# First blocks, new-token stages, weight loads and output rows rearranged in an eight-core encoder layer

## The chip, the cores and the metric

The kernel runs on all 8 NeuronCores of one Trainium2 chip. Each core works on two of the 16 prompt streams and two of the 16 streams with new tokens, and no core waits for another. The metric is the device time of the slowest core in microseconds (us). The profile shows one execution, on the slowest of its cores.

## The reference

One layer of a streaming encoder: an RMSNorm, one wide input projection, two branches that run beside each other, a gated merge, an output projection and a residual add.

```python
h = rms_norm(x, norm_g)
mq, mk, mv, mo, mz, mi, mf, aq, ak, av, az, gm, ga = split(h @ w_in + b_in)
q, k = split(silu(causal_conv(concat(mq, mk), conv_buf, conv_w, conv_b)))
h_m, C, n, m = mlstm(q, k, mv, mi, mf, C0, n0, m0)
h_m = sigmoid(mo) * rms_norm(h_m, m_head_g)
h_a = band_attention(rms_norm(aq), rms_norm(ak), av, rel_bias)
u_m = (h_m * silu(mz)) @ w_bm
u_a = (h_a * silu(az)) @ w_ba
y = x + (sigmoid(gm) * u_m + sigmoid(ga) * u_a) @ w_out
```

Model width 1024; mLSTM 4 heads of 128, attention 8 heads of 64; the convolution has 4 taps. Prompts have 2048 tokens from an empty state. New tokens (16 a stream) start from a state that is read in (C, n, m, the last conv rows, and a cache of K and V). The states, the last conv rows and the last K and V rows are outputs too.

## The kernel before, in words

**Tiles.** A core's two prompts are cut into 8 tiles of 512 tokens (0 to 7); the 32 new tokens of its two streams form one small tile, `SM`, whose groups run beside those of tile 0 with the same weights.

**Groups.** `group_list` (L63) writes the order of TensorE's groups out by hand, each of 8 matmuls into one of three PSUM banks `pA`: `fm` are projections with features on the partitions (L647), `tm` those with tokens on the partitions (mv and av, L659), `gb` the branch projections (L836), `go` the output projection (L851). In the pairs, a group of one kind alternates with one of another. Tile 0 begins with mq, mk, mo and mz alone, then aq with mv and ak with av; then az, ga0, mq and mk of tile 1 and gm0. In later tiles wout0 of tile i-1 alternates with mq of tile i+1, and wout1 with mk.

**Light steps.** `plan` (L182) puts all other steps between the groups, at fractional positions: x loads and norms (`xl`, `xa`, `xb`), gates (`gt`, `sc`, `gc`), the steps behind each projection (`fv`, `ft`, `fu`), mLSTM and attention steps. The result is one list, `ORDER`; every engine's program walks it in order and does its part of each step, with semaphores between (`at`, `tick`, `turn`). So a step's place in the list fixes what stands behind it on each engine.

**Weights.** 17 pieces, each of 4 chunks of 256 KB in bf16, pass through a ring of 12 chunk slots (`ring`). At its first use a piece is loaded by POOL's DMA from `w_all` with a cast (L1375), and SP stores it to `wscr` (L1526); later tiles reload it from `wscr` on SP's queue (L1520). The pieces mv, av, wout0 and wout1 are loaded whole (4 chunks at once), the others chunk by chunk, into the next place of the ring in cyclic order. A load is issued when the last users of all the chunks that it overwrites are done:

```python
        while q < len(loads) and all(pos[last_use[x]] <= i for x in need[q]):
            out.append(("wl", q)); q += 1
```

**x blocks.** A tile's x comes in 4 blocks of 128 tokens through two buffers `xin`: SP loads (L1553), ACT squares with a row sum (L895, into `xs`, which is overwritten after), POOL makes the factor `rsx` (L1446, L1449), DVE scales into `xs` (L1104), PE transposes (L629), DVE multiplies by the norm weights into `hT` (L1112). ACT's square of the next block waits until the transposes of this one have read `xs`. ACT's program starts with the DMAs of its constants (L861), then of the states C and n of the new tokens (L863, L865).

**Behind the projections.** mq and mk: ACT evicts twice (L940 to `zr`, L946 to `CA` with the last tap), DVE adds three taps (L1182), ACT takes tanh (L985), DVE makes the product (L1190). aq and ak: ACT squares (L952), PE sums over a head (L667), ACT makes the root (L990, L993), DVE scales (L1198, L1228). The new tokens' groups go through the same steps, one for each group of 128 features, with 32 columns.

**`stage`.** One buffer takes the bias tables at the start, the conv rows (L1245) and the K and V rows that are outputs (L1252, L1018); each user waits until the store of the one before has landed.

**Output rows.** For each `go` group SP reloads the residual row (L1505) one group ahead into one of three buffers `ybuf`, DVE adds the projection (L1357), SP waits for that and stores (L1595). SP's weight loads stand behind that wait in the list.

## Time and profile before

| | before |
|---|---|
| median of 3 runs | 1734.91 us (1730.11 to 1737.76) |
| the profiled execution | 1736.09 us |
| its span on the slowest core | 1734.5 us |
| spans of the 8 cores | 1694.1 to 1734.5 us |
| PE, DVE, ACT, POOL busy | 1367.6, 848.1, 812.4, 322.3 us |

The profiled execution's own time is the one that durations from the trace add up to. A row of the timeline gives start, length, engine, source line, operation and operands, then in brackets how long the engine stood idle before it and what released it. SPq, ACTq and POOLq are DMA issues. The tiles are told apart by the gate matmuls (L637), which come once a tile: tile 1's are at 350 us, then 581, 767, 953, 1128, 1308 and 1492. The first projection (L647) starts at 52, and aq of tile 0 at 154.

### The profile page before, as it was taken

How to read it: one execution, taken by the hardware profiler on the slowest of the kernel's cores; microseconds unless marked ns; L12 is line 12 of the kernel's file. 1: busy time of each engine (PE TensorE's matmuls, PEld its weight loads, DVE VectorE, ACT ScalarE, POOL GpSimd, SP SyncE). 2: the span in 40 equal slices, each digit the busy share in tenths (PEclk: the TensorE clock that was granted, in tenths of full speed). 3: DMA queues.
4: the chain of work that ended last, by engine and by line, in shares of the span. 5: the costliest groups of instructions: out<-in, count | busy, mean ns of one | idle time of the engine just before them, and what ended most of it. 6: DMA issues, size and time to landing. Idle time of an engine off the chain costs nothing.

```text
span 1734.5 us, 30017 instructions; the slowest of 8 cores (1694.1 to 1734.5 us)
## 1 busy us (share of the span) xinstructions
PE 1367.6 (79%) x8976; PEld 685.1 (39%) x8976; DVE 848.1 (49%) x1620; ACT 812.4 (47%) x1665; POOL 322.3 (19%) x509
## 2 busy tenths in 40 slices
PE   0557837797767899788986998799878987889857
PEld 0223314443433445444443444344434453434423
DVE  1453424653335744565456545663566455653422
ACT  1363524554433555455464545465545554455401
POOL 5110212113210112111221122112211131121211
PEclk9867968899988999899998999899989998999979
DMA  8375656337574255424725263526243634262274
GB/s 146 80 129 123 114 88 100 74 74 133 123 170 146 84 164 162 138 86 117 217 92 183 79 193 107 161 100 192 90 153 127 171 109 146 79 189 80 92 182 140
DMA packets 116727, 222.72 MB, mean 128 GB/s; under 512 B 24406, under 2 KB 29034, under 8 KB 111964
## 3 DMA queue, kind: packets, MB, share of 16 engines
q1 hardware_dynamic: 95076, 199.95, 39.7%
q0 software_dynamic: 18224, 20.20, 8.7%
q8 instruction: 79, 1.29, 0.3%
q10 hardware_dynamic: 3272, 0.65, 0.3%
q14 instruction: 76, 0.62, 0.1%
HBM read 200.78 MB, written 40.17 MB: 139 GB/s over the span
## 4 chain that ended last, share of the span: by engine, by line
PE 46%; DMA 15%; DVE 13%; issue 12%; ACT 9%; SPq 2%; ACTq 1%; POOL 1%; DVEq 1%; POOLq 0%
PE ps_pA L647 22%; DMA wscr<-sb_ring 6%; PE ps_pA L659 5%; PE ps_pA L851 4%; DMA sb_ring<-wscr 4%; DVE sb_CA L1182 4%; PE ps_pA L836 4%; PE ps_pS L760 2%; PE ps_pXA L776 1%; ACT sb_CA L946 1%; DVE sb_aqT L1228 1%; SPq L1520 1%; DMA sb_ybuf<-x_p 1%; ACT sb_TH L985 1%; PE ps_pT L629 1%
## 5 line engine op out<-in xcount | busy, mean ns | idle before, releaser
L647 PE MATMUL ps_pA<-sb_hT,sb_ring 128*128 128x512 bf16 x2816 | 711.4, 400 | 13.4 <-DMA sb_ring<-wscr 5.2
L647 PEld LDWEIGHTS ps_pA<-sb_hT,sb_ring 128*128 128x128 bf16 x2816 | 272.2, 102 | 323.2 <-issue 78.3
L1052 ACT ACTIVATE sb_PT<-ps_pS 128x512 bf16<-128x512 f32 x280 | 167.5, 598 | 142.9 <-PE ps_pS L760 141.5
L851 PE MATMUL ps_pA<-sb_ring,sb_mixT 128*128 128x512 bf16 x512 | 134.7, 413 | 56.4 <-DMA sb_ring<-wscr 53.2
L978 ACT ACTIVATE sb_thg<-ps_pA,sb_bfm_h 128x512 bf16<-128x512 f32 x128 | 88.2, 689 | 172.3 <-PE ps_pA L647 131.8
L1182 DVE SCALAR_TENSOR_TENSOR sb_CA<-sb_zr,sb_cw,sb_CA 128x512 f32<-128x512 bf16 x192 | 146.0, 761 | 14.6 <-DVE sb_CA L1182 0.9
L760 PE MATMUL ps_pS<-sb_aqT,sb_KTr 128*128 128x128 bf16 x1120 | 112.2, 224 | 44.8 <-ACT sb_PT L1052 42.5
L1488 POOL TENSOR_TENSOR sb_mixT<-sb_scr 128x512 bf16<-128x512 f32 x64 | 90.1, 1408 | 300.6 <-DVE sb_scr L1350 280.2
L1350 DVE SCALAR_TENSOR_TENSOR sb_scr<-sb_thg,ps_pA 128x512 f32<-128x512 bf16 x128 | 85.4, 684 | 102.0 <-PE ps_pA L836 86.1
L659 PE MATMUL ps_pA<-sb_ring,sb_hT 128*128 128x512 bf16 x512 | 129.0, 398 | 6.5 <-DVE sb_QR L1198 4.3
L760 PEld LDWEIGHTS ps_pS<-sb_aqT,sb_KTr 128*128 128x128 bf16 x1120 | 79.4, 100 | 100.6 <-issue 73.5
L940 ACT ACTIVATE sb_zr<-ps_pA,sb_bfm 128x512 bf16<-128x512 f32 x64 | 44.2, 690 | 145.4 <-PE ps_pA L647 86.1
L1104 DVE TENSOR_SCALAR sb_xs<-sb_xin,sb_rsx 128x1024 bf16<-128x1024 f32 (+1 forms) x34 | 26.8, 789 | 157.2 <-POOL sb_rsx L1449 157.2
L1357 DVE SCALAR_TENSOR_TENSOR sb_ybuf<-ps_pA,sb_ybuf 128x512 f32<-128x512 f32 x68 | 46.7, 686 | 106.4 <-PE ps_pA L851 80.0
L851 PEld LDWEIGHTS ps_pA<-sb_ring,sb_mixT 128*128 128x128 bf16 x512 | 50.6, 104 | 114.1 <-issue 73.3
L964 ACT ACTIVATE sb_TH<-ps_pA,sb_bfm_h 128x512 bf16<-128x512 f32 x72 | 46.3, 643 | 102.7 <-PE ps_pA L647 99.7
L1454 POOL TENSOR_TENSOR sb_rho<-sb_wcol,sb_mhalf 128x4 f32<-128x4 f32 (+1 forms) x34 | 37.2, 1095 | 294.4 <-DVE sb_wcol L1275 294.3
L1198 DVE TENSOR_SCALAR sb_QR<-ps_pA,sb_bfm 128x512 bf16<-128x512 f32 (+1 forms) x72 | 49.8, 692 | 82.5 <-ACT sb_qsq L952 82.2
L1190 DVE SCALAR_TENSOR_TENSOR sb_qkT<-sb_TH,sb_CA 128x512 bf16<-128x512 bf16 x64 | 46.0, 719 | 77.7 <-ACT sb_TH L985 77.7
L629 PE MATMUL ps_pT<-sb_identb,sb_xs 128*128 128x128 bf16 (+1 forms) x272 | 22.2, 229 | 68.8 <-DVE sb_xs L1104 44.0
L776 PE MATMUL ps_pXA<-sb_Vr,sb_PT 128*128 128x65 bf16 x1120 | 46.1, 196 | 38.3 <-POOL sb_PT L1461 16.9
L659 PEld LDWEIGHTS ps_pA<-sb_ring,sb_hT 128*128 128x128 bf16 x512 | 49.5, 101 | 64.7 <-issue 18.4
(230 smaller groups left out, 1959.4 us busy)
## 6 DMA issues: line engine op xcount, KB each, us to landing
sb_ring<-wscr SPq DMA_DIRECT2D x364, 256.0 KB, 6.2
sb_ring<-wscr SPq DMA_DIRECT2D x28, 1024.0 KB, 5.9
sb_xin<-x_p SPq DMA_DIRECT2D x32, 512.0 KB, 5.8
sb_ybuf<-x_p SPq DMA_DIRECT2D x64, 256.0 KB, 3.9
y_p<-sb_ybuf SPq DMA_DIRECT2D x64, 256.0 KB, 2.5
sb_ring<-w_all POOLq DMA_DIRECT2D x52, 256.0 KB, 9.8
wscr<-sb_ring SPq DMA_DIRECT2D x52, 256.0 KB, 5.9
sb_ring<-w_all POOLq DMA_DIRECT2D x4, 1024.0 KB, 9.6
```

Of the source, the lines that this page charges most:

```text
L647: i = pe.matmul(pA[b][:, 0:NT], lhsT=wv[:, kc, :], rhs=hTv[p][:, kc, 0:NT], start=(kc == 0), stop=(kc == 7))
L659: pe.matmul(pA[b][0:n, :], lhsT=hTv[p][:, kc, c0:c0 + n], rhs=wv[:, kc, :], start=(kc == 0), stop=False)
L760: i = pe.matmul(pS[:, i4 * 128:(i4 + 1) * 128], lhsT=KTv[:, slot, h // 2, kt * 128:(kt + 1) * 128], rhs=aqv[sm][:, h, c0:c0 + 128], start= ...
L776: i = pe.matmul(pXA[:, o0:o0 + 65], lhsT=PTv(nk)[:, h, jj, :], rhs=Vv[:, slot, kt, h, :], start=(jj == 0), stop=(jj == nk - 1))
L836: i = pe.matmul(pA[b][:, 0:NT], lhsT=wbp[:, m, cc, :], rhs=src[:, cc, 0:NT], start=(cc == 0), stop=(cc == 3))
L851: i = pe.matmul(pA[b][0:n, :], lhsT=mixv[sm][:, dc, c0:c0 + n], rhs=wov[:, dc, :], start=(dc == 0), stop=(dc == 7))
L978: act.activation(out=thgv[sm][:, toff, 0:NT], in_=pb[:, 0:NT], func=AF.Tanh, bias=bfm_h[:, ch:ch + 1], scale=0.5).then_inc(*tick("a_thg", ...
L1052: act.activation(out=PT[:, nb * 512:(nb + 1) * 512], in_=pS[:, :], func=AF.Exp, scale=0.125) \
L1182: dve.scalar_tensor_tensor(out=acc, in0=z, scalar=cw[:, ch * 4 + jt:ch * 4 + jt + 1], in1=acc, op0=ALU.mult, op1=ALU.add).then_inc(*tick(" ...
L1198: dve.tensor_scalar(out=QR[qr][:, 0:NT], in0=pA[b][:, 0:NT], scalar1=bfm[:, ch:ch + 1], scalar2=None, op0=ALU.add).then_inc(*tick("d_qr", ...
L1350: dve.scalar_tensor_tensor(out=scrv[sm][:, m, 0:NT], in0=thgv[sm][:, 4 * m + d4, 0:NT], scalar=1.0, in1=pA[b][:, 0:NT], op0=ALU.add, op1=A ...
L1488: pool.tensor_tensor(out=mixv[sm][:, dc, 0:NT], in0=scrv[sm][:, 0, 0:NT], in1=scrv[sm][:, 1, 0:NT], op=ALU.add) \
```

## The change

1. The order of tile 0: mq alternates with mo, mk with mz; az with mq of tile 1, ga0 with mk of tile 1. The groups are the same.
2. The first four x blocks are loaded at once, into `xin` (two), `scr` and `ybuf`. The squares of all come first (into `haT2`, which nothing uses yet), the scaled blocks go to two halves of `PT`. The x step is split into square (`xa`), scale (`xc`) and transposes (`xb`). POOL issues three weight chunks, waits for x block 2, then issues the rest. The loads of C and n move from ACT's queue to SP's, behind the scale of block 3. The memset of `mixT` is dropped, that of `aqT` moves to DVE.
3. The new tokens' steps behind mq/mk, aq, ak, mz and az are done once for all their features: 8 wider DVE operations for the taps, one tanh; one sum over heads and one root for aq and ak each. Their K rows leave through `scr`.
4. Every piece is loaded as 4 single chunks, into slots from a list of free slots: a slot is refilled by the next load as soon as its chunk's last use is done. Groups that read a whole piece wait for its chunks one at a time.
5. Residual rows and output rows go to ACT's queue: at each `go` step ACT stores the row before (behind DVE's add of it) and reloads the row after (behind the store of the row three before). There are 136 such transfers, 16 in a prompt tile.
6. The steps `ft` and `fu` of aq and ak come half a group later, the attention steps half a group later; `stage` has two halves with an order of their own. Some semaphores are merged.

```diff
-    pair("mq", 0, None, 0)
-    pair("mk", 0, None, 0)
-    pair("mo", 0, None, 0)
-    pair("mz", 0, None, 0)
+    pair("mq", 0, "mo", 0)
+    pair("mk", 0, "mz", 0)
     for i in range(NP):
...
+        if i == 0:
+            pair("az", 0, "mq", 1)
+            pair("ga0", 0, "mk", 1)
+            pair("gm0", 0, None, 0)
+            continue
...
+            light += [(-3, (k, 0, j)) for k in ("xl", "xa") for j in range(4)] + [(-3, (k, 0, j)) for j in range(4) for k in ("xc", "xb")]
...
-                    light += [(k + 1, ("fv", i, name, c4)), (k + 1.6, ("ft", i, name, c4)), (k + 3.2, ("fu", i, name, c4))]
+                    light += [(k + 1, ("fv", i, name, c4)), (k + 2.1, ("ft", i, name, c4)), (k + 3.6, ("fu", i, name, c4))]
...
-        light += stretched(a_marks(T), at[("tm", i, "av", 3)] + (2.7 if i else 3), at[("fm", i + 1, "aq", 0)] + 0.9 if i + 1 < NP else end - 1.8)
+        light += stretched(a_marks(T), at[("tm", i, "av", 3)] + (3.2 if i else 6), at[("fm", i + 1, "aq", 0)] + 0.9 if i + 1 < NP else end - 1.8)
...
+    light += [(at[("fm", 0, "mk", 3)] + 1.5, ("ft", SM, "mk", 3)), (at[("fm", 0, "mk", 3)] + 3, ("fu", SM, "mk", 3))]
...
-        while q < len(loads) and all(pos[last_use[x]] <= i for x in need[q]):
-            out.append(("wl", q)); q += 1
+    free, holder, place, need = list(range(NCHUNK)), {}, [], []
+    out = []
+    for s in [None] + raw:
+        if s is not None:
+            out.append(s)
+            for q in LN.get(s, ()):
+                if last_use[q] == s:
+                    free.append(place[q])
+        while free and len(place) < len(loads):
+            w = free.pop(0)
+            out.append(("wl", len(place)))
+            need.append(holder.get(w))
+            holder[w] = len(place)
+            place.append(w)
...
+        def xin_of(n):
+
+            return xinv[:, n % 2, :] if n not in (2, 3) else (scr[:, :], ybuf[:, 0:1024])[n - 2]
...
+            def reload(y):
...
+                if y >= 3:
+                    W.wait_ge(*at(f"s_y{y % 3}", y - 3))
...
+                act.dma_start(out=ybv[0:su["n"], y % 3, :], in_=x[su["b"], su["t0"]:su["t0"] + su["n"], eh * 512:(eh + 1) * 512]) \
+                    .then_inc(*tick(f"l_y{y % 3}", y, 16))
+
+            def store(y):
...
+                W.wait_ge(*at("d_y", y))
+                act.dma_start(out=(y_s if small(t) else y_p)[su["b"], su["t0"]:su["t0"] + su["n"], eh * 512:(eh + 1) * 512],
+                              in_=ybv[0:su["n"], y % 3, :]).then_inc(*tick(f"s_y{y % 3}", y, 16))
...
+                elif kind == "go":
+                    y = YN[key]
+                    if y == 0:
+                        reload(0)
+                    else:
+                        store(y - 1)
+                    if y + 1 < len(YK):
+                        reload(y + 1)
...
+                    dve.tensor_tensor(out=CAs, in0=zsv[:, :, :, 0:16], in1=tap(0), op=ALU.mult).then_inc(*tick("d_tap", (key, 0)))
...
+                        elif q == 3:
+                            W.wait_ge(*at("l_x2", (0, 2)))
...
-                        pool.memset(mixT[:], 0.0)
-                        pool.memset(aqT[:], 0.0)
...
+                        W.wait_ge(*at("d_xs", (0, 3)))
+                        sp.dma_start(out=Cfs[g][:, :, 0:128], in_=st_C[g].rearrange("h k v -> k h v")).then_inc(*tick("l_sC", (g, "C"), 16))
...
-                elif kind == "go":
-                    y = YN[key]
-                    if y == 0:
-                        reload(0)
-                        reload(1)
-                    elif y + 1 < len(YK):
-                        reload(y + 1)
-                    su, eh = T.subs[s[2] % T.nsub], s[2] // T.nsub
-                    W.wait_ge(*at("d_y", y))
-                    sp.dma_start(out=(y_s if sm else y_p)[su["b"], su["t0"]:su["t0"] + su["n"], eh * 512:(eh + 1) * 512],
-                                 in_=ybv[0:su["n"], y % 3, :]).then_inc(*tick(f"s_y{y % 3}", y, 16))
```

## Rows read from the trace of the kernel before

**Rows 1.** Page, busy us (share of the span) and instructions of each engine
```profile
PE 1367.6 (79%) x8976; PEld 685.1 (39%) x8976; DVE 848.1 (49%) x1620; ACT 812.4 (47%) x1665; POOL 322.3 (19%) x509
```

**Rows 2.** Table by stage: stretch, length, busy us of each engine, granted clock, DMA share, GB/s
```profile
52.00:154.00 102.00, 61.40 (x341) 27.90 (x341) 47.51 (x112) 48.82 (x125) 12.18 (x32) 0.75 0.54 99
154.00:228.00 74.00, 62.01 (x334) 25.85 (x334) 30.33 (x69) 35.72 (x90) 15.33 (x25) 0.87 0.63 110
228.00:350.00 122.00, 73.54 (x680) 42.87 (x678) 54.81 (x115) 48.48 (x108) 21.24 (x40) 0.80 0.50 89
...
767.00:953.00 186.00, 159.77 (x1065) 80.88 (x1064) 100.69 (x180) 99.60 (x193) 31.17 (x53) 0.94 0.47 142
```

**Rows 3.** PE's waits, whole run: us in total, times, longest us
```profile
PE ps_pA L851 <- DMA sb_ring<-wscr: 53.2, 6, 13.0
PE ps_pT L629 <- DVE sb_xs L1104: 44.0, 6, 26.0
...
PE ps_pA L647 <- ACT sb_CA L946: 20.7, 7, 5.6
PE ps_pT L629 <- DVE sb_stage L1252: 20.5, 1, 20.5
```

**Rows 4.** Timeline of the start: start us, length us, engine, line, operation
```profile
4.45 2.11 ACTq L861 DMA_DIRECT2D sb_gqk<-gqk  x1
...
15.17 6.21 ACTq L865 DMA_DIRECT2D sb_ybuf<-st_n  x1
...
22.77 1.06 ACT L895 ACTIVATE sb_xs<-sb_xin 128x1024 bf16<-128x1024 f32 x1
...
25.12 0.75 DVE L1104 TENSOR_SCALAR sb_xs<-sb_xin,sb_rsx 128x1024 bf16<-128x1024 f32 x1 [4.70 <-POOL sb_rsx L1449]
...
26.02 1.01 PE L629 MATMUL ps_pT<-sb_identb,sb_xs 128*128 128x128 bf16 x8 [26.02 <-DVE sb_xs L1104]
...
27.14 1.23 DVE L1112 TENSOR_TENSOR sb_hT<-ps_pT,sb_gx 128x1024 bf16<-128x1024 bf16 x1 [1.26 <-PE ps_pT L629]
...
52.24 3.59 PE L647 MATMUL ps_pA<-sb_hT,sb_ring 128*128 128x512 bf16 x8
```

**Rows 5.** Timeline of ACT, two conv groups of tile 0
```profile
72.55 0.69 ACT L940 ACTIVATE sb_zr<-ps_pA,sb_bfm 128x512 bf16<-128x512 f32 x1 [2.96 <-DVE sb_qkT L1190]
...
79.38 0.69 ACT L940 ACTIVATE sb_zr<-ps_pA,sb_bfm 128x512 bf16<-128x512 f32 x1 [2.96 <-DVE sb_qkT L1190]
```

**Rows 6.** PE's waits, 154 to 228
```profile
PE ps_pXA L667 <- ACT sb_qsq L952: 9.2, 8, 1.9
```

**Rows 7.** Timeline of SP, 226 to 260
```profile
253.52 5.26 SPq L1575 DMA_DIRECT2D k_s<-sb_stage  x2
```

**Rows 8.** Chain that ended last, tile 1: start us, us, what
```profile
541.40 8.59 DMA sb_ybuf<-x_s
```

**Rows 9.** PE's waits, 767 to 953
```profile
PE ps_pS L760 <- ACT sb_PT L1052: 5.8, 7, 2.4
PE ps_pXA L667 <- ACT sb_qsq L952: 4.0, 3, 1.8
```

**Rows 10.** Timeline around the second half of the output projection, tiles 4 and 7
```profile
912.95 0.34 SPq L1595 DMA_DIRECT2D y_p<-sb_ybuf  x1
...
913.55 5.61 SPq L1520 DMA_DIRECT2D sb_ring<-wscr  x9
...
920.16 3.57 PE L851 MATMUL ps_pA<-sb_ring,sb_mixT 128*128 128x512 bf16 x8 [8.09 <-DMA sb_ring<-wscr]
...
926.81 1.89 PE L851 MATMUL ps_pA<-sb_ring,sb_mixT 128*128 128x512 bf16 x8
...
1661.69 5.50 PE L851 MATMUL ps_pA<-sb_ring,sb_mixT 128*128 128x512 bf16 x16 [13.01 <-DMA sb_ring<-wscr]
```

**Rows 11.** Page, DMA issues: count, KB each, median us from issue to landing
```profile
sb_ring<-wscr SPq DMA_DIRECT2D x364, 256.0 KB, 6.2
sb_ring<-wscr SPq DMA_DIRECT2D x28, 1024.0 KB, 5.9
```

More of the change, by code:

```diff
@@ L267, in plan, with loads_of @@
-    LN = {s: load_no(s) for s in raw if s[0] in ("fm", "tm", "gb", "go")}
+        whole = name in TM or name[:4] == "wout"
+        for c in range(4) if whole else (s[3],):
+            if (s[1], name, c) not in load_of:
+                load_of[(s[1], name, c)] = len(loads)
+                loads.append((PIDX[name], c))
+    def loads_of(s):
+        t, name = 0 if s[1] == SM else s[1], piece_of(s)
+        return [load_of[(t, name, c)] for c in (range(4) if name in TM or name[:4] == "wout" else (s[3],))]
@@ L268, in plan @@
+    LN = {s: loads_of(s) for s in raw if s[0] in ("fm", "tm", "gb", "go")}
     last_use = {}
     for s in raw:
-        if s in LN:
-            last_use[LN[s]] = s
-    place, holder, need, w = [], [None] * NCHUNK, [], 0
-    for q, (g, c, n, t) in enumerate(loads):
-        if w + n > NCHUNK:
-            w = 0
-        place.append(w)
-        need.append(sorted({holder[x] for x in range(w, w + n) if holder[x] is not None}))
-        for x in range(w, w + n):
-            holder[x] = q
-        w = (w + n) % NCHUNK
@@ L281, in plan @@
-    pos = {s: i for i, s in enumerate(raw)}
-    out, q = [], 0
-    while q < len(loads) and not need[q]:
-        out.append(("wl", q)); q += 1
-    for i, s in enumerate(raw):
-        out.append(s)
-        while q < len(loads) and all(pos[last_use[x]] <= i for x in need[q]):
-            out.append(("wl", q)); q += 1
+        for q in LN.get(s, ()):
+            last_use[q] = s
+    free, holder, place, need = list(range(NCHUNK)), {}, [], []
[3 more added lines that the diff above has]
+            out.append(s)
+            for q in LN.get(s, ()):
+                if last_use[q] == s:
[6 more added lines that the diff above has]
+            place.append(w)
@@ L289, in plan @@
     first = {}
-    for k, (g, c, n, t) in enumerate(loads):
-        first.setdefault((g, c), k)
+    for k, piece in enumerate(loads):
+        first.setdefault(piece, k)
     bank, n = {}, 0
@@ L307, in numbered @@
 def numbered(test):
-    line = [s[1:] for s in ORDER if test(s)]
+    line = [s[1:] for s in ORDER if len(s) > 2 and test(s)]
     return {k: i for i, k in enumerate(line)}, line
@@ L324 @@
 for _s in ORDER:
-    if _s in LOADNO and FIRST[LOADS[LOADNO[_s]][0:2]] == LOADNO[_s] and LOADNO[_s] not in FIRST_USE.values():
-        FIRST_USE[_s] = LOADNO[_s]
+    for _q in LOADNO.get(_s, ()):
+        if FIRST[LOADS[_q]] == _q and not any(_q in v for v in FIRST_USE.values()):
+            FIRST_USE.setdefault(_s, []).append(_q)
 HT_END = {t: [s for s in ORDER if s[0] in ("fm", "tm") and s[1] == t][-1] for t in range(9)}
@@ L980, in scalar_program @@
                 elif kind == "fu" and s[2][0] == "m":
[L981 removed]
+                    if sm:
+                        W.wait_ge(*at("d_tap", (key, 7)))
+                        act.activation(out=THs, in_=scr[:, 0:256], func=AF.Tanh, scale=0.5).then_inc(*tick("a_th", key))
+                        continue
+                    th, ca = THN[key] % 2, ZN[key] % 3
                     W.wait_ge(*at("d_tap", (key, 2)))
@@ L1065, in scalar_program @@
                             .then_inc(*tick("a_Ps", (t, j, hg), ends=[("S", (s, hg))]))
+            store(len(YK) - 1)
         def vector_program(dve):
             W = Waits(dve)
+            dve.memset(aqT[:], 0.0)
+            dve.memset(aqs, 0.0).then_inc(*tick("d_set", "zeros"))
             W.wait_ge(*C.total("l_const"))
@@ L1541, in sync_program @@
                 if kind == "x0":
-                    turn("stage", s)
+                    turn("st0", s); turn("st1", s)
                     for g in range(2):
                         sp.dma_start(out=stage[3 * g:3 * g + 3, :], in_=st_conv[g]).then_inc(*tick("l_sconv", g, 16))
+                    for g in range(2):
+                        W.wait_ge(*at("d_xs", (0, 3)))
+                        sp.dma_start(out=Cfs[g][:, :, 0:128], in_=st_C[g].rearrange("h k v -> k h v")).then_inc(*tick("l_sC", (g, "C"), 16))
+                        with nc.allow_non_contiguous_dma("one column"):
+                            sp.dma_start(out=Cfs[g][:, :, 128:129], in_=st_n[g].rearrange("h (k o) -> k h o", o=1)) \
+                                .then_inc(*tick("l_sC", (g, "n"), 16))
                     for g in range(2):
```

472 lines of the change are left out of this document (254 added, 218 removed).

## The prediction

> **What bounds the kernel now.** I read the page first: PE is busy 79% of the span, DVE, ACT and POOL half of it or less [rows 1], so the time is PE's work plus PE's gaps. The table by stage says where the gaps are [rows 2]. The tile from 767 to 953, a late one, has PE busy 159.8 of 186 us at granted clock 0.94. In tile 0 (52 to 350) PE is busy 61.4 of 102, 62.0 of 74 and 73.5 of 122, and at 0.75 to 0.87, so that part of the busy time is matmuls at the lower level (1.2 GHz). The list of PE's waits names the gaps [rows 3]: L851, the second half of the output projection, waits 53.2 us in six waits for a weight reload; the transposes of x wait 44.0; the mq/mk groups wait 20.7, in seven waits, for ACT's evictions; one transpose waits 20.5 for the buffer `stage`. These are the places that the change touches.
>
> **The change part by part.** The sum is made against the profiled execution, 1736.1 us (span 1734.5 and 1.6 around it); the median shown is 1.2 lower.
>
> *Start, now 52.2 us to the first projection* [rows 4]. ACT squares no x block before 22.8, because behind its constants it issues st_C and st_n, which end at 21.4; its constants end about a microsecond behind gqk's issue, near 7.6. The blocks then go one by one: the scale of DVE (0.75), eight transposes (1.01), the eviction (1.23), and the next square only after that. With four buffers the squares can run from about 9, behind a table load, to about 15 (four at 1.06 and a short read-out each). What stays serial is DVE and PE: 0.75+1.01+1.23 plus two handovers, about 3.3 a block, 13 for four; then the two new-token blocks, 5. POOL's wait for x block 2 and nine weight issues stand ahead of its rsx; nine issues take SP 5.61 [rows 10], of which I leave 2 uncovered. 15+2+13+5 = 35, so **-16.5**. Bounds: -10 if the loads of 2 MB of x and three chunks are late by 6; -22 if the chain overlaps better. The state loads, four transfers, go to SP behind the fourth scale; behind them stand only the first stores of weights, and their reader, the new tokens' recurrence, comes stages later. The memset of aqT goes to DVE, which is idle then; that of mixT drops out. Both cost nothing while DVE waits for x; uncovered, one memset would be 3.5.
>
> *mq to mz, 102 us* [rows 2, 3, 5]. A group with its new tokens comes every 6.8 us (72.55 to 79.38 on ACT): ACT waits 2.96 for DVE's product, PE 20.7/7 = 2.96 for ACT's eviction: a ring of handovers, not work. The change takes out of it the new tokens' three taps, tanh and product of every group (later eight wider ones for all), and puts an mo or mz group between two conv groups. What is then left is the busiest engine: ACT 48.8, DVE 47.5, PE 16 groups of 1.89 [rows 10] and the new tokens' small ones, some 36 at the full clock (2.4 GHz). I take 65, **-37**. The bounds are 82 (-20: the ring stays, a third shorter) and 44 (-58: DMA work, 0.54 of 102 = 55, less the chunks moved into the start).
>
> *aq, ak, 74 us* [rows 2, 6]. L667 waits 9.2 us here for the squares, eight times, behind the prompt's and the new tokens' groups alike; the new tokens' eight norm matmuls become two and the prompt's come half a group later. The waits go, and some 3 us of work at the lower clock: **-12**, bounds -5 and -18.
>
> *az to gm0, 122 us* [rows 2, 3, 7]. The 20.5 stall goes: k_s waited on `stage`, whose store SP issues at 253.5 behind two weight stores' landings. k_s now leaves from scr, and stage has two halves. mq1 and mk1, alone before, run between az and ga0. **-32**; bounds -20 (the stall alone) and -45 (PE's 73.5 at the clock of a late tile).
>
> *Tile 1* [rows 8]. SP still stores each first-used chunk and reloads behind its landing. I credit the end of the wout1 wait (about 8) and a third of the 8.59 us in which the chain stands for a residual row behind weight loads: **-11**, bounds 0 and -20.
>
> *Tiles 2 to 6* [rows 9, 10]. wout1 is fetched as one 1 MB piece into a place that only the last group of wout0 frees, so the load is issued after it and PE stands 8.1 us; the eight matmuls behind it take 3.57 in place of 1.89, the lower clock (1.2 GHz), and some 0.4 is lost after them. As single chunks each slot is refilled when its own chunk is done, 11 ahead. With 2 of the 4.0 us of waits on the squares and 1 of the 5.8 on the exponentials, for the later steps, that is 13 a tile. Against it ACT's new issues: 16 transfers at SP's 0.34 = 5.4 a tile, beside matmuls of 1.89 a group and ACT at 99.6 of 186 [rows 2]; I charge 1.6. 11.5 x 5 = 58; a fifth goes to waits that come next (PE for the exponentials): **-47**. Bounds -25 and -75 (the 8.1 alone, two fifths given back; 15 a tile, all of the waits on the squares among it). *Tile 7*: its wait is 13.0 [rows 10]: **-11**, bounds -5 and -18.
>
> A new wait stands on ACT: ahead of each store it waits for DVE's residual add of the group before, and ahead of each reload for the landing of an older store. Behind it queue the evictions of mq and mk, and so PE. The add is done about when the next output group begins, so I price the wait at nothing and keep the case where it isn't for the rivals.
>
> Sum: -16.5-37-12-32-11-47-11 = -166.5, so **1570**. All bounds on one side give 1651 and 1480.
>
> Smaller transfers: a 256 KB load lands in 6.2 us, a 1 MB load in 5.9 [rows 11], and nine issues take 5.61 [rows 10], so four single chunks in flight cost 3 x 0.62 = 1.9 us of SP, which has idle time, and no landing time on PE's path. The Trainium skill ("DMA: Bandwidth & Descriptors", Bandwidth) says that transfers should be batched to at least 1 MiB for three quarters of the peak rate; this speaks against the change, and by it the sum would be that of the fourth rival.
>
> The y move: the late row of tile 1 was issued behind weight loads [rows 8]. I count no gain beyond the third of it, 3, in tile 1's term. The Trainium skill ("DMA: Bandwidth & Descriptors", Issuing engines are not separate DMA queues) says that another issuing engine saves the issue time alone; by it that third goes, and the sum is 1573.
>
> **The rivals.**
> *DMA sets the pace of tile 0.* From rows 2, its three stages hold 0.54 x 102 + 0.63 x 74 + 0.50 x 122 = 163 us of DMA work; my 65+62+90 = 217 asks a share of 0.75. If no more than 0.63 can be had, 163/0.63 = 258, +41: **1611**. For it: no stage in rows 2 shows more, and each chunk passes twice (load, store). Against: the one wait for weights in rows 3 is of L851, which runs behind tile 0. Chance 0.20.
> *ACT pays for y rows.* 136 transfers; at 0.34 uncovered each +46: **1616**; at 0.9 +122: **1692**. Chance 0.12.
> *Slower.* The same place at a higher price: an issue holds ACT longer than SP, as at gqk (2.11) or st_n (6.21) [rows 4], and PE waits for the evictions behind it. The mechanism decides from 166.5/136 = 1.22 us a transfer; at 2.11 it is +287: **1857**. Against: SP issues the same rows at 0.34 beside many weight loads [rows 10]. Chance 0.05.
> *Single chunks gain nothing.* Each 256 KB transfer would take as long as a 1 MB one in sequence, 4 x 6.2 against 5.9, and the stalls of rows 10 would stay: 1570+47+11 = **1628**. Against: the nine issues of rows 10, and landings no longer than the large one's [rows 11]. [...] Chance 0.03.
> *Better.* Tile 0 near its low bounds and little given back: **1520**. Chance 0.08.
>
> **How the numbers follow.** My forecast has 0.52, at 1570. The range 1505 to 1645 takes in the forecast with its own bounds (not all missing on one side), DMA, the lower part of ACT's price, the single chunks and the better case; left out are the upper part of ACT's price, the slower case and the tails, about 0.18. About 0.5% (8.7 us) is what a measurement of this kernel can tell from no change. Slower by more: 0.05, that rival; within: 0.02, between it and ACT's price; faster: 0.93.
>
> **What would show it.** Right: the first projection at about 36 us; gates of tile 1 at about 253 in place of 350; no wait of L629 on stage; L851 without a weight wait near 8 us; late tiles some 9 us shorter at a clock above 0.94; y rows on ACT's queue at 0.3 to 0.5 each. Wrong: waits of PE on ACT's evictions (L647 on ACT) that grow beside ACT's transfers; tile 0 with waits of PE on loads from w_all, and a DMA share at 0.63 in it; a wait on weights that only moved from L851 to L647 or L659; late tiles as long as before, with the time in waits of L760 on the exponentials.

## The result, and the profile after

The changed kernel takes 1644.5 us (median of four runs, 1637.8 to 1657.1), 1734.9 before on the same chip: a ratio of 0.949, interval 0.942 to 0.957, from undisturbed runs alone, as all times and ratios below. The profiled execution took 1646.4 (span 1644.5), 89.7 less than the profiled one before. The forecast was 166.5 less.

Where the time went is read from a table by stage of the changed kernel, cut where the first projection, aq and the gates of the tiles start, and one group behind the start of az (207; 228 in rows 2). Columns as in [rows 2].

```profile
41.00:113.00 72.00, 47.02 (x302) 23.29 (x300) 32.89 (x63) 43.90 (x107) 15.13 (x38) 0.82 1.02 145
113.00:207.00 94.00, 65.18 (x359) 27.26 (x360) 41.45 (x84) 39.34 (x86) 16.32 (x24) 0.84 0.57 110
207.00:327.00 120.00, 79.45 (x656) 46.09 (x656) 50.22 (x105) 45.93 (x103) 22.56 (x39) 0.79 0.43 80
327.00:544.00 217.00, 176.53 (x1245) 90.24 (x1242) 105.44 (x202) 100.69 (x207) 51.70 (x86) 0.91 0.59 142
719.00:891.00 172.00, 158.89 (x1078) 81.78 (x1077) 103.36 (x178) 99.86 (x194) 31.42 (x53) 0.97 0.56 153
1409.00:1644.00 235.00, 189.65 (x1206) 95.07 (x1204) 97.41 (x189) 89.52 (x181) 40.99 (x39) 0.93 0.47 128
```

Set beside the stages of before, of which rows 2 hold four:

| stretch | before | after | measured | predicted | measured, medians of the 8 cores |
|---|---|---|---|---|---|
| to the first projection | 52.2 | 40.8 | -11.4 | -16.5 | -14.0 |
| mq to mz | 102 | 72 | -30 | -37 | -32.4 |
| aq, ak | 74 | 94 | **+20** | -12 | **+15.3** |
| az to gm0 | 122 | 120 | **-2** | -32 | **-3.0** |
| tile 1 | 231.3 | 216.6 | -14.7 | -11 | **+0.2** |
| tiles 2 to 6 | 911.2 | 865.0 | -46.2 | -47 | -41.6 |
| tile 7 | 242.0 | 235.7 | -6.3 | -11 | -10.6 |

The profile shows the slowest core, core 1 before and core 7 after. The last column takes each stage's median over the traces of all eight cores, before and after, and cuts az at its own first group (225.9 before and 199.6 after on the two profiled cores).

So the late tiles came out nearly as forecast, and of the 77 us that are missing, 62 lie in two stages of tile 0; by the medians tile 1 misses its 11 as well. In neither stage of tile 0 is PE's work the bound (65 of 94 us, 79 of 120).

The page shows the late tiles' gain: weights no longer hold PE. Line, reader, tile and form; busy us and mean ns; idle time before it and what ended most of it. L859 is L851 of [rows 3].

```profile
PE 1344.3 (82%) x8954; PEld 684.4 (42%) x8954; DVE 858.9 (52%) x1580; ACT 808.7 (49%) x1640; POOL 330.1 (20%) x519
...
L859 PE MATMUL ps_pA<-sb_ring,sb_mixT 128*128 128x512 bf16 x512 | 128.1, 398 | 2.4 <-POOL sb_mixT L1583 2.4
...
sb_ring<-wscr SPq DMA_DIRECT2D x476, 256.0 KB, 4.0
```

The 53.2 us of waits before L851 are 2.4 before L859, and none of it is a weight. A single chunk lands in 4.0 us, where the 1 MB load took 5.9 [rows 11].

**Tile 0, aq and ak.** POOL's waits from 40 to 330 (us in total, times, longest us) begin with one that had been 9.3 us in three waits in the same stages of before:

```profile
POOL sb_ring L1474 <- DMA wscr<-sb_ring: 116.8, 15, 17.1
```

L1474 is POOL's weight load: it waits until the store of the chunk that last stood in its slot has landed. POOL works in order, so what stands behind the load in its queue waits too. The timeline of all engines between 186 and 218 shows twice what that is; in brackets the idle time before an instruction and what ended it:

```profile
187.00 0.85 SPq L1604 DMA_DIRECT2D wscr<-sb_ring  x2
...
191.86 0.63 POOL L1474 DMA_DIRECT2D sb_ring<-w_all  x1 [17.07 <-DMA wscr<-sb_ring]
...
193.44 1.02 POOL L1549 TENSOR_TENSOR sb_rho<-sb_wcol,sb_mhalf 16x4 f32<-16x4 f32 x1
...
194.56 0.74 DVE L1375 TENSOR_TENSOR sb_hm<-ps_pXM,sb_rho 16x256 bf16<-16x256 f32 x2 [0.24 <-POOL sb_rho L1549]
...
195.12 0.70 PE L749 MATMUL ps_pXM<-sb_vu,sb_ktok 16*128 16x129 bf16 x4 [8.34 <-DVE sb_hm L1375]
...
214.41 0.53 POOL L1474 DMA_DIRECT2D sb_ring<-w_all  x1 [12.97 <-DMA wscr<-sb_ring]
...
215.19 0.53 POOL L1528 MEMSET sb_C_f<- 128x516 f32 x1
...
215.81 0.63 ACT L1068 ACTIVATE sb_Cdec_b<-sb_C_f 128x516 bf16<-128x516 f32 x1 [4.14 <-POOL sb_C_f L1528]
216.35 0.58 ACT L1072 ACTIVATE sb_ktok<-ps_pT 128x512 bf16<-128x512 bf16 x1
...
217.07 0.58 PE L795 MATMUL ps_pT<-sb_identb,sb_haT 128*128 128x128 bf16 x4 [4.54 <-ACT sb_ktok L1072]
```

SP issues the store at 187.00, POOL's load gets away at 191.86, then a 1-us factor (rho), then DVE, then PE, which has stood for 8.34 us. None of these instructions is long; PE waits for an engine that is 20% busy, because that engine waits for a store that SP issued late. SP in its turn waits for slots that PE has to free (97.5 us in 14 waits from 40 to 330).

**Tile 0, az to gm0.** The stall of 20.5 us on `stage` before a transpose of x is gone, as forecast. In its place stand many small waits. DVE's list of waits, 40 to 330, begins with:

```profile
DVE sb_qkT L1258 <- ACT sb_TH L1017: 58.5, 16, 6.7
```

One round of it, from the timeline of all engines:

```profile
271.94 0.69 ACT L964 ACTIVATE sb_zr<-ps_pA,sb_bfm 128x512 bf16<-128x512 f32 x1 [1.30 <-PE ps_pA L654]
...
272.53 0.77 ACT L972 ACTIVATE sb_CA<-ps_pA,sb_cwb,sb_cw 128x512 f32<-128x512 f32 x1
...
273.19 0.63 ACT L1017 ACTIVATE sb_TH<-sb_CA 128x512 bf16<-128x512 f32 x1
...
273.92 0.69 DVE L1258 SCALAR_TENSOR_TENSOR sb_qkT<-sb_TH,sb_CA 128x512 bf16<-128x512 bf16 x1 [4.06 <-ACT sb_TH L1017]
274.53 2.45 DVE L1250 SCALAR_TENSOR_TENSOR sb_CA<-sb_zr,sb_cw,sb_CA 128x512 f32<-128x512 bf16 x3
276.90 0.42 DVE L1411 COPY sb_KTr<-ps_pT 128x512 bf16<-128x512 bf16 x1
...
277.47 0.59 PE L833 MATMUL ps_pT<-sb_identb,sb_ha 128*128 128x128 bf16 x4 [5.57 <-DVE sb_KTr L1411]
```

The tanh at 273.19 belongs to an older conv group; its input was ready long before. But in ACT's queue it stands behind the evictions of the newest group (271.94, 272.53), and those wait for PE. DVE's product waits 4.06 for the tanh; behind the product stand the taps and a copy that PE's transpose needs; PE waits 5.57 for the copy. A ring again: PE, ACT, DVE, PE. A line of the diff that neither the lines shown above nor the prediction's sum has makes it: for tiles 0 and 1 the change drops the shorter distances of a conv group's taps (ft) and of its tanh and product (fu) behind its projection, in groups, and gives them those of the late tiles.

```diff
-                elif i < 2:
-                    light += [(k + 1.2, ("ft", i, name, c4)), (k + 2.7, ("fu", i, name, c4))]
                 else:
                     light += [(k + 2, ("ft", i, name, c4)), (k + 4, ("fu", i, name, c4))]
```

**Tile 1.** Its -14.7 is luck: the core that was profiled before took 231.3 us for it, but the median of the eight cores is 217.3 before and 217.5 after. What the weight loads gave back was taken up by a new wait of PE, for the exponentials; its longest is 17.6 to 20.7 us on every core. PE's waits in tile 1, before and after:

```profile
PE ps_pS L760 <- ACT sb_PT L1052: 4.1, 3, 3.7
PE ps_pS L770 <- ACT sb_PT L1092: 26.7, 4, 17.6
```

Part of the chain that ended last there shows that ACT is not its source. It is tile 0's chain again: the store of a chunk, POOL's load behind it, POOL's small factor of the state `C_f`, and only then ACT and PE.

```profile
439.57 7.01 DMA wscr<-sb_ring
...
448.39 0.51 POOL sb_ring L1474
448.92 1.07 POOL sb_C_f L1530
...
453.43 0.58 PE ps_pS L770 x4
```

### The profile page after: what moved, and what is told of

Read it like the earlier page. It is cut to its first block, busy times and chain, and to the rows that moved or that the text cites. A ratio compares the mean times of both kernels' runs of the same rounds, so it can differ in the third digit from the quotient of the medians.

```text
span 1644.5 us, 30183 instructions; the slowest of 8 cores (1616.5 to 1644.5 us)
## 1 busy us (share of the span) xinstructions
PE 1344.3 (82%) x8954; PEld 684.4 (42%) x8954; DVE 858.9 (52%) x1580; ACT 808.7 (49%) x1640; POOL 330.1 (20%) x519
## 4 chain that ended last, share of the span: by engine, by line
PE 52%; issue 11%; DVE 11%; DMA 11%; ACT 10%; ACTq 2%; POOL 1%; SPq 1%; DVEq 1%; POOLq 0%
PE ps_pA L654 27%; DMA wscr<-sb_ring 5%; PE ps_pA L846 4%; DVE sb_CA L1250 4%; PE ps_pA L666 4%; PE ps_pA L859 3%; PE ps_pS L770 3%; DMA sb_ybuf<-x_p 2%; DMA y_p<-sb_ybuf 2%; PE ps_pXA L786 1%; ACT sb_TH L1017 1%; ACT sb_PT L1092 1%; DMA sb_relc<-relb_c 1%; PE ps_pA L644 1%; SPq L1599 1%
## 5 line engine op out<-in xcount | busy, mean ns | idle before, releaser
L654 PE MATMUL ps_pA<-sb_hT,sb_ring 128*128 128x512 bf16 x2816 | 702.9, 397 | 14.3 <-ACT sb_QR L1000 5.3
L654 PEld LDWEIGHTS ps_pA<-sb_hT,sb_ring 128*128 128x128 bf16 x2816 | 267.6, 101 | 319.2 <-issue 76.4
L770 PE MATMUL ps_pS<-sb_aqT,sb_KTr 128*128 128x128 bf16 x1120 | 111.7, 224 | 72.9 <-ACT sb_PT L1092 70.8
L1583 POOL TENSOR_TENSOR sb_mixT<-sb_scr 128x512 bf16<-128x512 f32 x64 | 86.5, 1352 | 279.3 <-DVE sb_scr L1447 257.6
L859 PE MATMUL ps_pA<-sb_ring,sb_mixT 128*128 128x512 bf16 x512 | 128.1, 398 | 2.4 <-POOL sb_mixT L1583 2.4
L666 PE MATMUL ps_pA<-sb_ring,sb_hT 128*128 128x512 bf16 x512 | 125.5, 389 | 0.1
L1258 DVE SCALAR_TENSOR_TENSOR sb_qkT<-sb_TH,sb_CA 128x512 bf16<-128x512 bf16 x64 | 47.0, 734 | 118.3 <-ACT sb_TH L1017 118.3
L978 ACT ACTIVATE sb_qsq<-ps_pA,sb_bfm 128x512 bf16<-128x512 f32 x64 | 44.0, 687 | 90.8 <-PE ps_pA L654 90.6
L1474 POOL DMA_DIRECT2D sb_ring<-w_all x68 | 37.9, 565 | 190.1 <-DMA wscr<-sb_ring 144.9
L859 PEld LDWEIGHTS ps_pA<-sb_ring,sb_mixT 128*128 128x128 bf16 x512 | 49.5, 101 | 56.5 <-issue 11.2
L1404 DVE TENSOR_TENSOR sb_PT<-sb_PT,sb_EBM 128x1024 bf16<-128x1024 bf16 (+1 forms) x64 | 49.4, 771 | 42.0 <-ACT sb_PT L1092 42.0
L1267 DVE TENSOR_SCALAR sb_QR<-ps_pA,sb_bfm 128x512 bf16<-128x512 f32 x64 | 47.6, 744 | 45.1 <-ACT sb_qsq L978 43.0
```

What stands on the lines that cost most here:

```text
L654: i = pe.matmul(pA[b][:, 0:NT], lhsT=wv[:, kc, :], rhs=hTv[p][:, kc, 0:NT], start=(kc == 0), stop=(kc == 7))
L666: pe.matmul(pA[b][0:n, :], lhsT=hTv[p][:, kc, c0:c0 + n], rhs=v3(chunk(q), 2)[:, kc % 2, :], start=(kc == 0), stop=False)
L770: i = pe.matmul(pS[:, i4 * 128:(i4 + 1) * 128], lhsT=KTv[:, slot, h // 2, kt * 128:(kt + 1) * 128], rhs=aqv[sm][:, h, c0:c0 + 128], start= ...
L859: i = pe.matmul(pA[b][0:n, :], lhsT=mixv[sm][:, dc, c0:c0 + n], rhs=v3(chunk(q), 2)[:, dc % 2, :], start=(dc == 0), stop=(dc == 7))
L1267: dve.tensor_scalar(out=qr, in0=pA[b][:, 0:NT], scalar1=bfm[:, ch:ch + 1], scalar2=None, op0=ALU.add).then_inc(*tick("d_qr", key, ends=[(f ...
L1404: dve.tensor_tensor(out=PTv(nk)[:, hs, lo:hi, :], in0=PTv(nk)[:, hs, lo:hi, :], in1=EBMv[:, hs, e0:e0 + hi - lo, :], op=ALU.mult).then_inc ...
```

## The experiments

In versions with early stores line numbers are 4 higher (L1262 is L1258, L1478 is L1474). "Gate" is the start of tile 1 by the gate's matmul: 350.0 before, 327.3 in the changed kernel.

**Stores issued five groups earlier.** SP's list gets each store of a weight chunk ahead of five groups' reloads and their waits for PE.

```diff
+_G = [s for s in ORDER if s[0] in ("fm", "tm", "gb", "go") and s[1] != SM]
+_F, FIRST_USE = FIRST_USE, {}
+for _s, _v in _F.items():
+    FIRST_USE.setdefault(_G[max(_G.index(_s) - 5, 0)], []).extend(_v)
```

> The changed kernel, with SP issuing each first store of a weight chunk five groups ahead of the chunk's first use instead of at it. Theory A (in tile 0, POOL's chunk loads wait for stores that stand late in SP's order, 116.8 us of wait between 40 and 330, and POOL's small steps behind them hold DVE, ACT and PE): POOL's wait on stores falls under 40 us there, the gate of tile 1 comes at 300 or earlier instead of 327, tile 1 gets shorter too, total near 1610. Theory B (handovers between PE, ACT and DVE pace tile 0 after its first stage): POOL's wait falls, but the gate of tile 1 stays within 8 us of 327, total 1635 to 1650. Theory C (the DMA engines pace tile 0): POOL's wait goes over to loads that land later, gate at 320 or later.

Measured: 1625.3, ratio 0.934 (0.928 to 0.939), gate at 316.0. In POOL's waits, 40 to 320, the store nearly drops out:

```profile
POOL sb_ring L1478 <- DMA wscr<-sb_ring: 10.6, 2, 7.3
```

aq and ak take 81.5 (94 in the changed kernel), tile 1 207 (217), az to gm0 still 119.6. The medians of the eight cores say the same: 74.7 for 84.7, 206.9 for 217.5, 124.8 for 124.3. So the late stores are a cause, of some 10 to 12 us in one stage and 10 in tile 1, and not the cause of the last stage.

**Rows of x and y back on SP's queue.** The functions `reload` and `store` move to SP's program, called at the same output groups.

```diff
-                act.dma_start(out=ybv[0:su["n"], y % 3, :], in_=x[...
+                sp.dma_start(out=ybv[0:su["n"], y % 3, :], in_=x[...
```

> The changed kernel with residual rows and output rows back on SP's queue, in the old sequence. If the move is worth nothing, as the prediction priced it in the late tiles: tiles 2 to 6 stay at 170 to 176 us, total 1640 to 1655. If ACT pays for the rows (0.34 us or more each of 136): faster by 20 to 46, near 1610. If SP's waits for the residual add held weight loads back: waits of PE on ring loads return, 3 to 8 us a tile, total 1665 to 1695.

Measured: 1641.5, ratio 0.943 (0.937 to 0.950), gate at 321.1. The move alone is worth nothing that can be told from the intervals, and ACT pays nothing that can be told for its 136 transfers.

**Weights in pieces and in cyclic places again**, with ready checks by chunk kept.

```diff
-        while free and len(place) < len(loads):
-            w = free.pop(0)
+        n = 4 if name in TM or name[:4] == "wout" else 1
+        if w + n > NCHUNK:
+            w = 0
```

> The changed kernel with the old plan of the ring: places in cyclic order, and the four chunks of mv, av, wout0 and wout1 issued only when all four places are free (still as four transfers of 256 KB). If the list of free slots is what ends the wait for wout1: PE waits about 8 us before the second half of the output projection in each tile again, tiles 2 to 6 at 180 to 186 us, total 1690 to 1710. If the wait went for another reason (the rows on ACT's queue, smaller transfers): tiles stay at 170 to 176, total 1640 to 1655. Tile 0, by theory A: POOL's wait on stores is shorter with the old plan, and the gate of tile 1 comes earlier than 327.

Measured: 1644.5, ratio 0.946 (0.938 to 0.954), gate at 322.2. The waits of L865 (L859) on weights come back, but as 13 short ones, 21.6 us in all, and POOL's waits on stores sink from 116.8 to 32.8: the list of free slots brought most of them, since it wants a slot back right behind its last matmul. With these waits aq and ak shrink to 75.7 and tile 1 to 207.4 by the medians of the eight cores, as with early stores: a second edit that points to the same cause. In the whole time the two about cancel.

**Both together.** The edits of the last two.

> The changed kernel with both undone at once: the old plan of the ring and the rows on SP's queue. If either of the two is enough to end the wait for wout1 (each undone alone left tiles 2 to 6 at 170 to 181 us): the wait of PE at the second half of the output projection is back at 6 to 9 us in each tile, tiles 2 to 6 at 180 to 186, total 1680 to 1700. If the lags ended it: tiles as with one undone, total 1640 to 1655.

Measured: 1681.6, ratio 0.972 (0.964 to 0.979). PE's waits, whole run:

```profile
PE ps_pA L865 <- DMA sb_ring<-wscr: 47.7, 11, 9.4
```

The stall of the late tiles is back, and tiles 2 to 6 take 901 us, against 865 in the changed kernel and 911 before. By the medians of the eight cores they take 892, against 866 and 907; with one of the two undone 860 (rows) and 870 (pieces). So that gain is real, but it has two keys: single chunks, or rows that don't queue with the weights; either opens the lock alone. With the other edit already made, each seems worth little or nothing. The 10 to 15 us of the gain that stay with both undone belong to other edits and were not traced to one.

**mq1 and mk1 unpaired**, behind az and ga0 as before, and their taps and tanh at the old distances.

```diff
-            pair("az", 0, "mq", 1)
-            pair("ga0", 0, "mk", 1)
+            pair("az", 0, None, 0)
+            pair("ga0", 0, None, 0)
+            pair("mq", 1, None, 0)
+            pair("mk", 1, None, 0)
...
+                elif i == 1:
+                    light += [(k + 1.2, ("ft", i, name, c4)), (k + 2.7, ("fu", i, name, c4))]
```

> The changed kernel with the second half of the order of tile 0 undone: az, ga0, then mq and mk of tile 1 alone, then gm0, with the old lags of tile 1's conv steps. As predicted (the pairs save about 10 us over groups alone): the gate of tile 1 comes at 337 or later, total 1655. Theory B (each conv group pays one ring of handovers whoever stands beside it, and attention fills the rest): within 5 us of 327. If the pairs cost time in this stage: 315 or earlier, total 1630.

Measured: gate at 315.4, 12 earlier, and tile 1 223 long, 7 more; the runs go from 1623 to 1646 (ratio 0.939, 0.930 to 0.948). As it changed two things, it doesn't tell pairing from distance. The next one changes the distance alone.

**tanh and product half a group earlier**, in tiles 0 and 1, first alone and then with early stores:

```diff
-                    light += [(k + 2, ("ft", i, name, c4)), (k + 4, ("fu", i, name, c4))]
+                    light += [(k + 2, ("ft", i, name, c4)), (k + (3.5 if i < 2 else 4), ("fu", i, name, c4))]
```

At 3.5 the tanh stands ahead of the evictions of the group four further on, not after them.

> The changed kernel with only the tanh and product of mq and mk of tiles 0 and 1 half a group earlier, stores as in the changed kernel. If late stores and late tanh are two separate causes: the stage from az to gm0 (120 us) falls to about 96 as it did with early stores, aq and ak stay at 90 or more because POOL still waits 100 us or more for stores, total 1605 to 1618. If the earlier tanh only helps once the stores are early: total 1630 or more.

> Early stores, and the tanh and product of mq and mk of tiles 0 and 1 half a group earlier (3.5 groups behind their projection instead of 4), so that on ACT they stand ahead of the eviction of the conv group two behind, not after it. Theory B (the ring PE, ACT, DVE of each conv group paces the last stage of tile 0): DVE's wait for tanh, 58 us between 40 and 330, falls under 25, and the gate of tile 1 comes at 300 or earlier instead of 316; total near 1610. Theory D (the new tokens' attention paces that stage): gate within 5 us of 316, total within 6 of 1625.

Measured: alone, ratio 0.934 (0.923 to 0.945), gate at 286.4, 41 earlier, and a tile 1 of 228. With early stores 1590.1, ratio 0.919 (0.914 to 0.925), gate at 282.9, tile 1 206. Stages of the first, then of the second, and the second's wait of DVE for the tanh, 40 to 290:

```profile
39.60:100.60 61.00, 44.91 (x296) 22.50 (x300) 32.67 (x63) 44.21 (x108) 15.63 (x37) 0.87 1.20 172
100.60:190.00 89.40, 63.36 (x352) 26.90 (x358) 41.71 (x84) 38.61 (x85) 16.27 (x25) 0.84 0.63 123
190.00:286.30 96.30, 72.97 (x650) 43.73 (x660) 47.59 (x105) 46.52 (x105) 21.20 (x39) 0.84 0.55 98
```

```profile
38.80:106.70 67.90, 47.38 (x304) 23.94 (x304) 32.85 (x63) 44.45 (x108) 16.46 (x38) 0.81 1.23 172
106.70:187.10 80.40, 62.83 (x359) 26.61 (x359) 40.25 (x84) 38.78 (x85) 16.22 (x26) 0.88 0.63 124
187.10:282.90 95.80, 74.46 (x661) 43.71 (x662) 47.55 (x105) 46.38 (x105) 21.19 (x37) 0.84 0.60 95
```

```profile
DVE sb_qkT L1262 <- ACT sb_TH L1021: 29.7, 9, 8.0
```

From 120 us to 96 in both, with the pairing kept: half a group in an engine's order was worth 24 us in this stage, 20 by the medians of the eight cores (104.2 from 124.3). The first stage, which has the same steps of tile 0, gains too: 61 from 72, by the medians 62.4 from 71.6. There are two separate causes. Stores alone lower the ratio by 0.015, tanh alone by 0.016, both by 0.030: within the intervals they add up. With the tanh alone POOL still waits 80.7 us for stores in tile 0, and aq and ak keep their length (83.1 from 84.7 by the medians).

**tanh earlier in all tiles**: `k + 3.5` everywhere, with early stores.

> Early stores, and the tanh and product of mq and mk half a group earlier in all tiles. If the same ring costs time in late tiles (DVE waits for tanh 61 us there in all): tiles 2 to 6 fall from 171 to 166 to 169 each, total 1570 to 1582. If late tiles have the slack for it: within 5 us of 1590.

Measured: 1564.9, ratio 0.900 (0.893 to 0.907). Tiles 2 to 6 take 849, 17 less than without it there; DVE's waits for the tanh over the whole run are 42.3 us, from 118.3 in the changed kernel.

**The new tokens' attention over a longer stretch**, with early stores, then with the tanh as well (tiles 0 and 1, then all).

```diff
-    light += spread(a_units_s(S), at[("tm", 0, "av", 3)] + 2.3, at[("fm", 0, "gm0", 3)])
+    light += spread(a_units_s(S), at[("tm", 0, "av", 3)] + 2.3, at[("fm", 1, "aq", 3)])
```

> Early stores, and the new tokens' attention spread over 25 groups, up to aq of tile 1, instead of 18, up to the last gm0 group of tile 0. Theory D (its chain of transposes, copies and scores through one PSUM buffer paces the last stage of tile 0): the gate of tile 1 at 302 or earlier instead of 316, tile 1 longer by less than half of that, total 1612 to 1618. Theory B: gate within 5 us of 316, tile 1 up to 8 us longer, total 1625 to 1635.

> Early stores with both edits. If B and D each hold a part: the gains add, gate under 295, total near 1600. If only one holds: as the better one of the two alone, within 5 us.

> As the run before, with the new tokens' attention spread to aq of tile 1 too. Expected 4 us below the run before, as the spread gave 4 on top of the earlier tanh.

Measured: ratios 0.934, 0.916 and 0.894, each within the interval of the version without the spread. The gate comes earlier (299.5 for 316.0; 265.1 for 282.9), and tile 1 gets longer by about as much (219 for 207; 227 for 206). It moves work; a saving can't be told from the intervals.

**The start.** First with POOL's nine weight issues behind the factors for x, on top of the last version; then with DVE's constants (L1119 to L1131, their wait included) behind x block 3, on the changed kernel alone and on both.

```diff
-                        elif q == 3:
-                            W.wait_ge(*at("l_x2", (0, 2)))
...
+                        for q in ((), (3, 4), (5, 6), (7, 8, 9, 10, 11))[xn]:
```

```diff
-            W.wait_ge(*C.total("l_const"))
+            W.wait_ge(*C.total("l_gx"))
...
+                    if XN[key] == 3:
+                        constants()
```

> As the run before, with POOL's nine weight issues put behind its factors of the first x blocks, not ahead of them. If the issues (4.8 us) and the constants that land behind their loads (DVE waits for them until 20.8) hold the start: first projection at 34 to 36 us instead of 39 to 41, total 3 to 5 below the run before. If the later weight loads then hold the first projections: waits of PE on loads from w_all, first projection no earlier or total no lower.

> Edit: on the changed kernel alone, DVE works the small constants out (L1122 to L1131) behind x block 3 instead of ahead of block 0, and gx has a semaphore of its own. In the changed kernel's trace DVE stands until 20.84 us for the landing of relc, and the first scale begins at 21.80, while POOL has the first factor at 18.47. Theory A (the wait for the constants holds the start, and the weight issues stand right behind it): the first scale begins at about 18.6 and the first projection at 37.5 instead of 40.8; the time goes down by 3, which is less than three rounds can tell. Theory B (DVE's wait is covered by another): the first projection stays at 40 to 41.

> Edit: the version with early stores, tanh earlier in all tiles, the new tokens' attention spread, and POOL's nine weight issues behind the factors (1553.4, first projection at 40.7), and the constants behind x block 3. Theory A (two waits in a row: the constants until 21, and the weight issues until 17.5; only with both gone does the start come earlier): first scale at about 12.5, first projection at 31 to 34, and the time about 7 to 9 lower, about 1545. Theory B (a third wait, the landing of the state rows and of the new tokens' x, holds the first projection): it comes at 36 or later.

Measured, first projection: 40.7, 36.4 and 30.4 us (40.8 in the changed kernel). The changed kernel's timeline shows why the first edit gave nothing. The last constant is issued at 5.37 and lands 15 us later, behind the blocks of x and the first chunks, and DVE stands before it:

```profile
5.37 1.36 ACTq L869 DMA_DIRECT2D sb_relc<-relb_c  x1
...
8.12 1.06 ACT L922 ACTIVATE sb_haT<-sb_xin 128x1024 bf16<-128x1024 f32 x1
...
12.72 4.76 POOL L1474 DMA_DIRECT2D sb_ring<-w_all  x9 [3.91 <-DMA sb_scr<-x_p]
...
17.90 0.57 POOL L1544 TENSOR_TENSOR sb_rsx<-sb_rsx,sb_mhalf 128x1 f32<-128x1 f32 x1
...
20.84 0.19 DVE L1122 TENSOR_SCALAR sb_bfm_h<-sb_bfm 128x44 f32<-128x44 f32 x1 [15.11 <-DMA sb_relc<-relb_c]
...
21.80 0.75 DVE L1157 TENSOR_SCALAR sb_PT<-sb_xin,sb_rsx 128x1024 bf16<-128x1024 f32 x1
```

The first factor is there at 18.47, the first scale at 21.80. With the constants behind, the timeline of the version on the changed kernel has the scale right behind the factor:

```profile
16.88 0.75 DVE L1160 TENSOR_SCALAR sb_PT<-sb_xin,sb_rsx 128x1024 bf16<-128x1024 f32 x1 [11.14 <-POOL sb_rsx L1549]
...
36.41 3.59 PE L654 MATMUL ps_pA<-sb_hT,sb_ring 128*128 128x512 bf16 x8
```

So two waits lay in a row, and only without both is the start 10 us shorter. Yet none of it can be told at the end: 1640.6 on the changed kernel (0.946, 0.940 to 0.952), 1548.6 with all (0.895, 0.889 to 0.900) against 1553.4 without the constants' move (0.893, 0.884 to 0.902). In the last version the gate's first matmul in tile 0 comes at 57.8, at 59.4 without: most of the 10 us goes to a new wait. At the gate of tile 1 some 3 us are left by the medians of the eight cores (261.9 for 265.0). ACT's waits, 30 to 60:

```profile
ACT sb_stage L905 <- DMA sb_stage<-relb_t: 7.7, 1, 7.7
```

ACT stands at its exponentials of the table `relb_t`, and the evictions, and PE (8.1 us), behind it.

**Tile 1's x blocks from mq's third group on**, in place of mk's last: on early stores and tanh, and on all of the above.

```diff
-else at[("fm", 0, "mk", 3)],
+else at[("fm", 0, "mq", 2)],
```

> Edit: the kernel with early stores and tanh half a group earlier in tiles 0 and 1 (1590.1, gate of tile 1 at 282.9, third stage aq/ak 80.4 us with PE busy 62.8), and tile 1's four x blocks spread from mq's third group on instead of from mk's last. Theory A (the x blocks packed into the stage of aq and ak, by their squares on ACT, their scales on DVE and their transposes on PE, hold its groups up): that stage goes from 80 to 74 or less, the first stage grows by at most 3, and the gate of tile 1 comes at about 278. Theory B (the stage is held by its own handovers, norms and evictions, with PE busy 62 of it): the stage stays at 79 to 82 and the gate at 281 to 286.

> Edit: the one before, and tile 1's x blocks spread from mq's third group on. If the x blocks hold the stage of aq and ak, the gate of tile 1 comes 4 to 6 us earlier than in the one before, and the time with it; if not, gate and time are the same within 3 us.

Measured: 1596.3 (0.923, 0.917 to 0.929) and 1558.7 (0.898, 0.891 to 0.905), gates 8 and 17 us later. aq and ak take 82.9 with PE busy 62.4, near the 80.4 without the edit:

```profile
111.90:194.80 82.90, 62.41 (x351) 26.13 (x351) 38.61 (x82) 36.40 (x81) 14.79 (x22) 0.89 0.51 93
```

The x blocks do not hold that stage. They hold the one they came into: ACT waits 10.2 us there for a block of x to land, and PE 15.3 for the eviction behind it.

## Why the prediction was right and wrong

**Right: the late tiles.** -46.2 for -47 (-41.6 by the medians), with the mechanism that the prediction named: no weight wait before L859, granted clock 0.97 from 0.94, and most of it back when list and rows are both undone (36 of 46; 26 of 42 by the medians). The prediction put the cause in the chunks; the runs show that either half of the change is enough. The Trainium skill ("DMA: Bandwidth & Descriptors", Issuing engines are not separate DMA queues) says that another issuing engine saves only the issue time. With single chunks the runs agree (rows on SP 0.943, on ACT 0.949). With whole pieces they differ: 0.972 on SP, 0.946 on ACT, since an issue takes along the waits that stand ahead of it in its engine's order; the measurement decides.

**Right: the rivals that were put low.** ACT pays nothing that can be told for the rows. Single chunks cost no landing time: 4.0 us by the median, and no wait for a weight before L859. The Trainium skill's rule of at least 1 MiB for three quarters of the peak rate ("DMA: Bandwidth & Descriptors", Bandwidth) is about a rate; the core moved 135 GB/s on the mean. A lower rate is not yet a landing as late as a 1 MB load's, which the prediction's fourth rival took from it.

**Wrong: "az to gm0 -32".** The 20.5 stall did go. The step that failed is the move of the tanh to four groups, which was counted as free. It stands there behind evictions that wait for PE, and 24 us of the 30 that are missing came back with half a group (96 us; the prediction had 90); by the medians 20 of 29. The same step holds the 5 to 7 us by which "mq to mz -37" fell short: with the half group that stage takes 61 to 62, below the prediction's 65. The prediction's rule, to give a fifth of a gain to "waits that come next", was used for the late tiles and not for tile 0, where it was needed.

**Wrong: "aq, ak -12".** Two errors. A new wait: POOL's loads on SP's stores, 12 us by the run with early stores; the prediction gave ACT's new waits a rival and POOL's none. And a size: rows 2 have PE busy 62.0 of 74 in this stage, so 62 left no room for any wait. Without late stores it takes 81.5, or 80.4 with the tanh earlier as well and PE busy 62.8; the x blocks are not what fills the rest. Some 5 of the 32 us that are missing come from the cut, which puts az's first group into this stage. What is left over are the stage's handovers on norms, DVE's products and the new tokens' recurrence, read from the list of waits and not tried one by one.

**Right by luck: tile 1, -14.7 for -11.** By the medians it gained nothing (+0.2). Its two terms left out the same wait of POOL on SP's stores; with the stores early it takes 206.9 at the median, 10.4 less than before.

**Mis-sized: the start, -11.4 for -16.5.** The square began at 8.1, as forecast; DVE's wait for the constants was left out of the chain. With them behind, the first projection comes at 36.4, the prediction's 36. But its premise, that a shorter start is as much off the whole time, fell with the runs on the start: of 10 us some 3 were left at the gate of tile 1.

**Mis-sized on one core: tile 7, -6.3 for -11.** The weight wait of 13.0 [rows 10] is gone. By the medians tile 7 gains 10.6, and it takes 224.7 to 227.1 on the seven other cores; on the slowest core, with 235.7, the wait on ACT that the prediction priced at nothing, a reload behind the landing of an older store, takes some of it back. Timeline of the changed kernel, ACT's queue, DVE and PE:

```profile
1560.74 0.35 ACTq L888 DMA_DIRECT2D y_p<-sb_ybuf  x1
...
1573.69 0.33 ACTq L880 DMA_DIRECT2D sb_ybuf<-x_p  x1
...
1583.17 0.69 DVE L1454 SCALAR_TENSOR_TENSOR sb_ybuf<-ps_pA,sb_ybuf 128x512 f32<-128x512 f32 x1 [7.71 <-DMA sb_ybuf<-x_p]
1583.78 0.41 DVE L1432 TENSOR_TENSOR sb_haT<-ps_pT,sb_GAT 128x512 bf16<-128x512 bf16 x1
...
1584.34 0.58 PE L758 MATMUL ps_pT<-sb_identb,sb_hm 128*128 128x128 bf16 x4 [17.52 <-DVE sb_haT L1432]
```

By the chain of waits the store issued at 1560.74 lands 12.87 us later; only then is the reload issued, and it lands 9.4 later, and DVE's add, its next product and PE come behind. This was read from the trace; a fourth buffer for the rows wasn't tried.

**The DMA rival** had the right tile for the wrong reason. The share is 1.02 in the first stage, but that stage went down to 68 at a share of 1.23; the stages that missed had 0.57 and 0.43.

**At the range's edge:** 1644.5 lies half a us under the upper end, 1645, and 0.949 of 1734.9 is 1646.6, just above it. That it lies so near is no merit: the end stands there for the DMA case and the terms' own bounds, and the two causes found are in none of the rivals. One of the signs of being wrong did show, waits on the exponentials (42.5 us before, 70.8 after), but in tile 1 and by the stores, not in the late tiles.

Early stores, tanh and spread together give 1554 and 1556, 0.894 of the time before and about 0.94 of the changed kernel's; with the start's edits the same within the intervals.

## What to carry to other kernels

A DMA issue takes along every wait that stands ahead of it, and gives its own to everything behind it: when a change makes a buffer free earlier, look for who now waits for the buffer's last reader or store, on a queue that does other small work. In a schedule given in units of groups, price the place of each moved step in its engine's order, against the instruction just ahead of it; half a group was worth more than most of what this change moved. When two changes may cure the same stall, undo both as well as each. And compare a stage on all cores before its change is explained: two of the seven stages above looked otherwise on the slowest core alone.
